# Eleven warm-up products instead of fifteen, a new order of loads and splits, and one split over three banks for heads 0 to 3

## The chip, the cores and the metric

The kernel runs on the 8 cores of one Trainium2 chip, as one program with its own data on each core. The metric is the device time in microseconds of the slowest core; a smaller time is better. A core computes 128 of the 1024 output positions and shares no data with the others.

## The reference

A block of a hybrid decoder with 1024 positions of 1024 channels and 16 learned meta tokens in front. In float32:

- `hn = rmsnorm(h)`, `proj = hn @ w_in`; its columns are split into q, k, v (8 heads of 64), forget logits (8), two conformer parts (256 each) and three parts of a short convolution (256 each).
- Attention: `softmax(q k^T / 8 + c_q - c_k) v` under a causal mask, where c is the cumulated sum of `log_sigmoid(f_logit + b_forget)`.
- Conformer: `a * sigmoid(gate)`, a causal depthwise convolution of 31 taps, layer norm over the channels, silu, a 256 x 256 projection. Short convolution: `b * conv3(c * u)`.
- `h = h + concat(attn, conf, sc) @ w_out`, then `h = h + relu(rmsnorm(h) @ w_mlp1)^2 @ w_mlp2` with 4096 hidden channels, and a last rmsnorm. The meta tokens are dropped.

## The kernel before, in words

**Split products.** TensorE multiplies operands of the type fp32r. To keep float32's precision each operand is held as a high part (a rounded copy, written by ScalarE) and a low part (operand minus high part, written by VectorE or GpSimd), and each product is three matmuls: high by high, high by low, low by high (`three`, L1415 to L1417). So every weight goes through three hands: a transfer from memory, a copy on ScalarE, a subtraction on VectorE. Each engine works through its own list in the order in which the code writes it, and waits at semaphores; these lists are the schedule, and they are written by hand.

**Stages.** First TensorE warms up (L1462) on a tile of ones while the first transfers arrive. Then the values of all 9 token tiles (116 tokens each) are formed, k by k for the first four tiles; the product of k = 1 needs `wv_lo` of k = 1. Then a ring of 19 entries `w_1` of 1024 columns (`stream(e)`: ScalarE at L633, VectorE at L984) feeds queries, the conformer, the short convolution and the keys (`keys(p, i)`: pair p, chunk i of 348 tokens). Two halves of `w_hi` and `w_lo` are in turn, so `stream(e)` on ScalarE waits until entry e - 2 has been used.

**Attention.** For each of 8 heads: `scores` into three banks, `row_max` (VectorE, L1229), `exp` (ScalarE, L792), `transpose_weights` (TensorE, L1625), which puts 3 x 384 columns back into three banks, then `weights_hi` (ScalarE, L801) and `weights_lo` (VectorE, L1236), and `weigh` (L1634). In the kernel before, each bank is split by an instruction of its own, so that ScalarE, VectorE and TensorE follow one another bank by bank. Keys go from `key_evac` (VectorE, L1176) to `key_hi` and `key_again` (ScalarE, L773, L775, L784) and `key_lo` (VectorE, L1185, L1187). `key_evac` also frees the bank of the chunk two places further in TensorE's list of small products.

**Second set of weights.** 36 entries `w_2` of 2048 columns (1 MB): 4 for the output projection, 32 for the hidden layer, in 6 slots. Entries 0 to 2 (`direct`) have buffers of their own; the others pass through 7 buffers (`raw2`). `split_hi2` (ScalarE, L885) and `split_lo2` (VectorE L1262, GpSimd L554 for entry 0) split them; `split_parts(m)` says which are split in halves. SyncE issues the loads in its list's order, each behind the semaphore that frees its buffer. The load of `h` (L518) waits for the transposes of head 7.

**The way to the hidden layer.** `project_out(m, halves, rows)` multiplies entry m; half 0 of all entries gives the first 512 channels, and `wo_done` then releases `residual(0)` on VectorE (L1350), which releases the transposes of h (`residual_by_channels`, L1715), those `hn_hi` (ScalarE, L929), those `gained_lo` (VectorE, L1356), those the first hidden group `mlp1(0)`. From there TensorE goes through 16 hidden half steps, each with two entries.

Of the kernel before, what the change touches and what calls it, by code (L numbers as in the profile page):

```python
# [25 lines left out]
P = 128  # L26
D = 1024
# [50 lines left out]
HALVED_E = K_E[1]  # L78
AUG_SET = 11
PT_BANKS = (2, 0, 1)  # L80
N_E = 19
# [6 lines left out]

WARM_UP = 15
DIRECT = 3  # L90
# [34 lines left out]
def build(nc, xt, x_own, par, consts, pad, w_v, w_1, w_2, g_fin, out):  # L125
    with ExitStack() as ctx:
# [289 lines left out]
        def split_parts(m):  # L416

            return [slice(D * f, D * (f + 1)) for f in range(2)] if m in (0, 2, 4, N_E2 - 1) else [slice(0, 2 * D)]

# [32 lines left out]
        def _(sp):  # L452
# [45 lines left out]

            sp.wait_ge(fill_done, FILL_NO[f"k{PAIRS - 1}c0"] + 1)
            load_2(3)  # L500
            sp.wait_ge(fill_done, FILL_NO[f"k{PAIRS - 1}c1"] + 1)
            load_direct(0)
            load_2(4)
            sp.wait_ge(fill_done, FILL_NO[f"k{PAIRS - 1}c2"] + 1)
# [118 lines left out]
        def _(act):  # L623
# [171 lines left out]
            def weights_hi(hd):  # L795

                for n, b in enumerate(PT_BANKS):
                    act.wait_ge(t_done, NC3 * hd + n + 1)
                    if hd and n == 0:
                        act.wait_ge(pv_done, hd)  # L800
                    nc.scalar.activation(pt[0:TW, 0, 3 * P * b:3 * P * (b + 1)], ps[0:TW, 3 * (hd % 2) + b, 0:3 * P], ACT.Copy).then_inc(pthi_done, 1)  # L801
# [43 lines left out]
            weights_hi(2)  # L845
            exp(3)

            key_hi(2, (1,))
# [4 lines left out]
            key_again(4)  # L853
            stream(15)
            normalized(0)
# [37 lines left out]
            for o in range(2):  # L893
                nc.scalar.activation(mix_hi[:, 4 + o, :], ps[:, bank("pw"), P * o:P * (o + 1)], ACT.Identity,
                                     bias=prm[:, B_PW + o:B_PW + o + 1]).then_inc(conf_hi, 1)
            key_hi(3, (1,))
            key_again(6)
# [4 lines left out]
            mixed_hi(1)  # L902
            split_hi2(0, slice(0, 1))
            key_again(7)
            stream(18)
            split_hi2(0, slice(1, 2))
# [74 lines left out]
        def _(dve):  # L981
# [249 lines left out]
            def weights_lo(hd):  # L1231

                for n, b in enumerate(PT_BANKS):
                    dve.wait_ge(pthi_done, NC3 * hd + n + 1)
                    c = slice(3 * P * b, 3 * P * (b + 1))
                    nc.vector.tensor_tensor(pt[0:TW, 1, c], ps[0:TW, 3 * (hd % 2) + b, 0:3 * P], pt[0:TW, 0, c].bitcast(F32),  # L1236
                                            ALU.subtract).then_inc(ptlo_done, 1)
# [52 lines left out]
            key_lo(2, (1,))  # L1290
            layer_norm()
            out_sum(2)
            stream(15)
            row_max(4)
            weights_lo(3)
# [28 lines left out]
            mixed_lo(1)  # L1324
            out_sum(5)
            row_max(6)
            stream(18)
            row_max(7)
# [22 lines left out]

            def gained_lo(i):

                for k in range(4 * i, 4 * i + 4):
                    dve.wait_ge(hhi_done, k - k % 2 + 2)
# [4 lines left out]
            split_lo2(4, slice(1, 2))  # L1360
            gained_lo(0)
            residual(1)
            split_lo2(5)
            gained_lo(1)
            split_lo2(6)
# [46 lines left out]
        def _(pe):  # L1412
# [274 lines left out]
            def project_out(m, halves, rows=range(2)):  # L1687
# [17 lines left out]
                if m == 3 and 1 in rows:  # L1705
                    ins.then_inc(wo_done, 1)
                elif 1 in halves and 1 in rows:
                    ins.then_inc(w2_used, 1)
# [29 lines left out]
            gather(3)  # L1738
            project_out(3, (0,))
            project_out(2, (1,), (1,))  # L1740
            residual_by_channels(0)
            project_out(3, (1,))
# [135 lines left out]
```

## Time and profile before

| | us |
|---|---|
| median of 3 runs | 290.39 (289.99 to 291.05) |
| the profiled execution's own time | 290.54 |
| its span on the slowest core, core 0 | 288.8 |
| spans of the eight cores | 282.2 to 288.8 |
| mean granted clock of TensorE, cores 0 to 3 | 0.951 to 0.957 |
| the same, cores 4 to 7 | 0.971 to 0.986 |
| busy on core 0: TensorE | 278.0 (96%) |
| VectorE | 225.8 (78%) |
| ScalarE | 196.0 (68%) |
| GpSimd | 70.5 (24%) |

TensorE is busy for nearly the whole span, so time is gained only where it waits or where its clock is low. The other engines' idle time counts only where it ends a wait of TensorE. Times in the rows below are microseconds from the start of the span of core 0 if no other core is named.

### The profile page before, as it was taken

What the parts mean: (1) busy time and instruction counts of PE and PEld (TensorE: products, weight loads), DVE (VectorE), ACT (ScalarE), POOL (GpSimd) and SP (SyncE); (2) the same over time, 40 slices, a digit from 0 to 9 for tenths busy, and PEclk for the clock granted to TensorE, in tenths of its full rate; (3) what the DMA queues carried; (4) which work ended last, traced back from release to release, by engine and by line L of the source; (5) the groups of instructions that cost most, each with busy time, mean ns of one, the idle gap of its engine ahead of it and who ended that gap; (6) DMA issues with size and microseconds to landing.
All of it is one profiled execution on the core that took longest, in us unless ns stands there. A gap on an engine that the chain in (4) does not pass through costs nothing.

```text
span 288.8 us, 4495 instructions; the slowest of 8 cores (282.2 to 288.8 us)
## 1 busy us (share of the span) xinstructions
PE 278.0 (96%) x1690; PEld 252.4 (87%) x1690; DVE 225.8 (78%) x309; ACT 196.0 (68%) x289; POOL 70.5 (24%) x121
## 2 busy tenths in 40 slices
PE   8999999999999999998999798999999999999992
PEld 8999998999999999997999686778888888888881
DVE  3689992669978997989768888999978594867814
ACT  3879944962335858549469898999959548495603
POOL 0000002034589888672031970000000000000000
PEclk9999997999999999999999999998888998898898
DMA  7999144054053220202479599999999999995001
GB/s 164 282 307 329 70 148 145 0 151 142 2 176 130 75 72 4 61 13 75 145 291 291 193 298 313 303 306 313 346 333 353 337 362 335 351 344 176 0 0 73
DMA packets 12021, 56.36 MB, mean 195 GB/s; under 512 B 1480, under 2 KB 2632, under 8 KB 7392
## 3 DMA queue, kind: packets, MB, share of 16 engines
q1 hardware_dynamic: 11856, 55.85, 58.7%
q8 instruction: 13, 0.21, 0.3%
q10 hardware_dynamic: 144, 0.24, 0.3%
q14 instruction: 8, 0.07, 0.1%
HBM read 55.55 MB, written 0.52 MB: 194 GB/s over the span
## 4 chain that ended last, share of the span: by engine, by line
PE 86%; DVE 5%; DMA 4%; ACT 3%; issue 2%; ACTq 0%; DVEq 0%
PE ps L1415 24%; PE ps L1416 23%; PE ps L1417 23%; PE ps L1517 4%; DMA h<-in_x_own 4%; PE ps L1462 2%; PE ps L1625 2%; PE ps L1518 2%; PE ps L1769 1%; PE ps L1634 1%; DVE w_lo L984 1%; PE ps L1611 1%; ACT w_hi L633 1%; PE ps L1615 1%; DVE slot L1262 1%
## 5 line engine op out<-in xcount | busy, mean ns | idle before, releaser
L1415 PE MATMUL ps<-wv_hi,x 128*116 128x256 f32 (+1 forms) x144 | 41.2, 286 | 0.0
L1417 PE MATMUL ps<-wv_hi,x 128*116 128x256 f32 (+1 forms) x144 | 40.7, 282 | 0.0
L1416 PE MATMUL ps<-wv_lo,x 128*116 128x256 f32 (+1 forms) x144 | 40.6, 282 | 0.0
L1262 DVE TENSOR_TENSOR slot<-raw_r,slot 128x2048 fp32r<-128x2048 f32 (+1 forms) x16 | 33.8, 2152 | 1.6 <-ACT slot L885 1.5
L1415 PE MATMUL ps<-x,w_hi 128*128 128x348 f32 x96 | 31.6, 329 | 0.6 <-DVE w_lo L984 0.6
L1416 PE MATMUL ps<-x,w_hi 128*128 128x348 f32 x96 | 30.9, 322 | 0.0
L1417 PE MATMUL ps<-x,w_lo 128*128 128x348 f32 x96 | 30.7, 320 | 0.0
L885 ACT ACTIVATE slot<-raw_r 128x2048 fp32r<-128x2048 f32 (+1 forms) x16 | 28.1, 1804 | 0.0
L1415 PE MATMUL ps<-slot,at_hi 128*128 128x512 f32 (+1 forms) x66 | 27.7, 420 | 0.0
L1415 PE MATMUL ps<-slot,hn_hi 128*128 128x512 f32 x64 | 26.9, 421 | 0.3 <-DVE hn_lo L1356 0.3
L1416 PE MATMUL ps<-slot,at_hi 128*128 128x512 f32 (+1 forms) x66 | 27.1, 410 | 0.0
L1417 PE MATMUL ps<-slot,at_lo 128*128 128x512 f32 (+1 forms) x66 | 27.1, 410 | 0.0
L1417 PE MATMUL ps<-slot,hn_lo 128*128 128x512 f32 x64 | 26.6, 416 | 0.0
L1416 PE MATMUL ps<-slot,hn_hi 128*128 128x512 f32 x64 | 26.5, 415 | 0.0
L633 ACT ACTIVATE w_hi<-raw 128x1024 fp32r<-128x1024 f32 (+1 forms) x19 | 19.6, 1037 | 9.5 <-PE ps L1518 4.1
L1415 PEld LDWEIGHTS ps<-wv_hi,x 128*116 128x116 f32 x144 | 25.7, 178 | 0.2
L1416 PEld LDWEIGHTS ps<-wv_lo,x 128*116 128x116 f32 x144 | 25.7, 178 | 0.1
L1417 PEld LDWEIGHTS ps<-wv_hi,x 128*116 128x116 f32 x144 | 25.6, 178 | 0.0
L1262 DVE TENSOR_TENSOR slot<-raw_x,slot 128x2048 fp32r<-128x2048 f32 (+1 forms) x11 | 22.8, 2091 | 2.4 <-ACT slot L885 2.4
L601 POOL TENSOR_TENSOR dw<-dw,conf 128x128 f32<-128x128 f32 x30 | 20.5, 683 | 2.3
L984 DVE TENSOR_TENSOR w_lo<-raw,w_hi 128x1024 fp32r<-128x1024 f32 (+1 forms) x16 | 19.4, 1226 | 1.8 <-ACT w_hi L633 1.5
L1262 DVE TENSOR_TENSOR slot<-raw_l,slot 128x2048 fp32r<-128x2048 f32 x8 | 18.0, 2285 | 2.2 <-ACT slot L885 2.2
(217 smaller groups left out, 706.8 us busy)
## 6 DMA issues: line engine op xcount, KB each, us to landing
raw_r<-in_w SPq DMA_DIRECT2D x15, 1024.0 KB, 11.2
raw_x<-in_w SPq DMA_DIRECT2D x10, 1024.0 KB, 10.4
raw<-in_w SPq DMA_DIRECT2D x19, 512.0 KB, 4.0
raw_l<-in_w SPq DMA_DIRECT2D x8, 1024.0 KB, 13.1
direct<-in_w SPq DMA_DIRECT2D x3, 1024.0 KB, 6.6
x_raw<-in_xt SPq DMA_DIRECT2D x8, 290.0 KB, 10.9
x_raw<-in_xt SPq DMA_DIRECT2D x7, 232.0 KB, 8.4
raw<-in_w_v SPq DMA_DIRECT2D x4, 260.0 KB, 7.0
```

The costliest lines, as they stand in the source:

```text
L601: nc.gpsimd.tensor_tensor(dw[:, 1, :], dw[:, 1, :] if k else prm[:, B_DW + 1:B_DW + 2].broadcast_to([P, P]), tap[:, k % 2, :], ALU.add).th ...
L633: nc.scalar.activation(w_hi[:, e % 2, c], raw[:, raw_slot(n), c], ACT.Copy).then_inc(ring_hi, 1)
L885: nc.scalar.activation(slot2[m % SLOT2][:, 0, c], source2(m)[:, c], ACT.Copy).then_inc(hi2_done, 1)
L984: return nc.vector.tensor_tensor(w_lo[:, e % 2, c], raw[:, raw_slot(WV + e), c], w_hi[:, e % 2, c].bitcast(F32), ALU.subtract)
L1262: nc.vector.tensor_tensor(t[:, 1, c], source2(m)[:, c], t[:, 0, c].bitcast(F32), ALU.subtract).then_inc(lo2_done, 1)
L1415: nc.tensor.matmul(dst, stat[0], mov[0], start=first, stop=False)
L1416: nc.tensor.matmul(dst, stat[0], mov[1], start=False, stop=False)
L1417: return nc.tensor.matmul(dst, stat[1], mov[0], start=False, stop=last)
L1462: nc.tensor.matmul(ps[:, 0, 0:P], ones[:, :], ones[:, :], start=True, stop=True)
L1517: nc.tensor.matmul(dst[:, 0:2 * n], w[0][:, c], tokens[:, :, k, :], start=k == 0, stop=False)
L1518: ins = nc.tensor.matmul(dst[:, 0:n], w[1][:, c], tokens[:, 0, k, :], start=False, stop=k == KT - 1)
L1625: ins = nc.tensor.transpose(ps[0:TW, 3 * s + b, P * (t % 3):P * (t % 3 + 1)], p32[:, s, TW * t:TW * (t + 1)], ident)
```

## The change

The warm-up has 11 products instead of 15. Heads 0 to 3 split their transposed weights with one instruction per engine over three banks instead of three. Entries 3 and 5 of the second set are split in halves. SyncE's list has direct(0) ahead of entry 3, and entry 3 waits for one key chunk more. `stream(15)` and `stream(18)` come earlier in ScalarE's and VectorE's lists, `layer_norm` later in VectorE's; the first half of `split_hi2(0)` comes earlier in ScalarE's. Around the residual, VectorE does the low parts of `hn` and entry 5 in smaller pieces by turns, and TensorE does `project_out(3, (0,))` in two rows with `project_out(2, (1,), (1,))` between them. The amount of arithmetic is the same but for the warm-up.

```diff
@@ -77,6 +77,7 @@
 PW_E = 14
 HALVED_E = K_E[1]
 AUG_SET = 11
+WHOLE = 4
 PT_BANKS = (2, 0, 1)
 N_E = 19
 WV = 4
@@ -86,7 +87,7 @@
 WO_K = [4, 5, 0, 1, 2, 6, 7, 3]
 
 
-WARM_UP = 15
+WARM_UP = 11
 DIRECT = 3
 POOL_RING = (6, 7, 14, 16)
 POOL_LO = (0,)
@@ -415,7 +416,7 @@
 
         def split_parts(m):
 
-            return [slice(D * f, D * (f + 1)) for f in range(2)] if m in (0, 2, 4, N_E2 - 1) else [slice(0, 2 * D)]
+            return [slice(D * f, D * (f + 1)) for f in range(2)] if m in (0, 2, 3, 4, 5, N_E2 - 1) else [slice(0, 2 * D)]
 
         def hi2_count(m, part):
 
@@ -496,10 +497,9 @@
             def load_direct(m):
                 sp.dma_start(direct[m][:, :], w_2[m]).then_inc(s_direct[m], 16)
 
-            sp.wait_ge(fill_done, FILL_NO[f"k{PAIRS - 1}c0"] + 1)
-            load_2(3)
             sp.wait_ge(fill_done, FILL_NO[f"k{PAIRS - 1}c1"] + 1)
             load_direct(0)
+            load_2(3)
             load_2(4)
             sp.wait_ge(fill_done, FILL_NO[f"k{PAIRS - 1}c2"] + 1)
             sp.wait_ge(sc_copied, 2)
@@ -794,6 +794,13 @@
 
             def weights_hi(hd):
 
+                if hd < WHOLE:
+                    act.wait_ge(t_done, NC3 * (hd + 1))
+                    if hd:
+                        act.wait_ge(pv_done, hd)
+                    s = hd % 2
+                    nc.scalar.activation(pt[0:TW, 0, :].rearrange("p (b c) -> p b c", b=NC3), ps[0:TW, 3 * s:3 * s + 3, 0:3 * P], ACT.Copy).then_inc(pthi_done, NC3)
+                    return
                 for n, b in enumerate(PT_BANKS):
                     act.wait_ge(t_done, NC3 * hd + n + 1)
                     if hd and n == 0:
@@ -844,6 +851,7 @@
             key_hi(2, (0,))
             weights_hi(2)
             exp(3)
+            stream(15)
 
             key_hi(2, (1,))
             act.wait_ge(ln_step, 3)
@@ -851,7 +859,6 @@
             act.wait_ge(ln_act, 1)
             nc.scalar.activation(ln_rstd[:, :], ln_log[:, :], ACT.Exp, scale=-0.5).then_inc(ln_act, 1)
             key_again(4)
-            stream(15)
             normalized(0)
             query_rows((6,))
             key_hi(2, (2,))
@@ -893,6 +900,7 @@
             for o in range(2):
                 nc.scalar.activation(mix_hi[:, 4 + o, :], ps[:, bank("pw"), P * o:P * (o + 1)], ACT.Identity,
                                      bias=prm[:, B_PW + o:B_PW + o + 1]).then_inc(conf_hi, 1)
+            split_hi2(0, slice(0, 1))
             key_hi(3, (1,))
             key_again(6)
             stream(17)
@@ -900,9 +908,8 @@
             normalized(1)
             key_hi(3, (2,))
             mixed_hi(1)
-            split_hi2(0, slice(0, 1))
+            stream(18)
             key_again(7)
-            stream(18)
             split_hi2(0, slice(1, 2))
             exp(6)
             exp(7)
@@ -1230,6 +1237,12 @@
 
             def weights_lo(hd):
 
+                if hd < WHOLE:
+                    dve.wait_ge(pthi_done, NC3 * (hd + 1))
+                    s = hd % 2
+                    hi, lo = (pt[0:TW, part, :].rearrange("p (b c) -> p b c", b=NC3) for part in range(2))
+                    nc.vector.tensor_tensor(lo, ps[0:TW, 3 * s:3 * s + 3, 0:3 * P], hi.bitcast(F32), ALU.subtract).then_inc(ptlo_done, NC3)
+                    return
                 for n, b in enumerate(PT_BANKS):
                     dve.wait_ge(pthi_done, NC3 * hd + n + 1)
                     c = slice(3 * P * b, 3 * P * (b + 1))
@@ -1288,9 +1301,9 @@
             key_evac(2, 2)
             norm_statistics()
             key_lo(2, (1,))
-            layer_norm()
             out_sum(2)
             stream(15)
+            layer_norm()
             row_max(4)
             weights_lo(3)
             mixed_lo(0)
@@ -1323,8 +1336,8 @@
             key_lo(3, (2,))
             mixed_lo(1)
             out_sum(5)
+            stream(18)
             row_max(6)
-            stream(18)
             row_max(7)
             short_lo(0)
             short_evac(1, 1)
@@ -1349,19 +1362,21 @@
                 dve.wait_ge(wo_done, i + 1)
                 nc.vector.tensor_tensor(h[:, HALF * i:HALF * (i + 1)], ps[:, 6 + i, :], h[:, HALF * i:HALF * (i + 1)], ALU.add).then_inc(h_done, 1)
 
-            def gained_lo(i):
-
-                for k in range(4 * i, 4 * i + 4):
+            def gained_lo(ks):
+
+                for k in ks:
                     dve.wait_ge(hhi_done, k - k % 2 + 2)
                     nc.vector.scalar_tensor_tensor(hn_lo[:, k, :], h_channels(k), prm[:, G2 + k:G2 + k + 1],
                                                    hn_hi[:, k, :].bitcast(F32), ALU.mult, ALU.subtract).then_inc(hlo_done, 1)
 
             residual(0)
             split_lo2(4, slice(1, 2))
-            gained_lo(0)
+            gained_lo(range(4))
             residual(1)
-            split_lo2(5)
-            gained_lo(1)
+            split_lo2(5, slice(0, 1))
+            gained_lo((4, 5))
+            split_lo2(5, slice(1, 2))
+            gained_lo((6, 7))
             split_lo2(6)
             dve.wait_ge(hstd_done, 1)
             nc.vector.reciprocal(h_rstd[:, 0:1], h_std[:, 0:1]).then_inc(hrstd_done, 1)
@@ -1704,6 +1719,8 @@
                         ins = three(ps[:, 6 + i, :], (mix_hi[:, k, :], mix_lo[:, k, :]), (w[:, 0, c], w[:, 1, c]), 2 * m + j == 0, 2 * m + j == KT - 1)
                 if m == 3 and 1 in rows:
                     ins.then_inc(wo_done, 1)
+                elif m == 3:
+                    pass
                 elif 1 in halves and 1 in rows:
                     ins.then_inc(w2_used, 1)
 
@@ -1736,8 +1753,9 @@
             fold_out(3)
             project_out(2, (1,), (0,))
             gather(3)
-            project_out(3, (0,))
+            project_out(3, (0,), (0,))
             project_out(2, (1,), (1,))
+            project_out(3, (0,), (1,))
             residual_by_channels(0)
             project_out(3, (1,))
```

## Rows read from the trace of the kernel before

**Rows 1.** The page's first line: busy us (share of the span) and instructions of TensorE
```profile
PE 278.0 (96%) x1690; PEld 252.4 (87%) x1690; DVE 225.8 (78%) x309; ACT 196.0 (68%) x289; POOL 70.5 (24%) x121
```

**Rows 2.** Who TensorE waited for: us in total, times, longest
```profile
PE ps L1517 <- DVE w_lo L984: 2.0, 1, 2.0
PE ps L1415 <- DVE w_lo L984: 0.6, 1, 0.6
PE ps L1415 <- DVE slot L1262: 0.6, 1, 0.6
PE ps L1415 <- DVE hn_lo L1356: 0.3, 1, 0.3
```

**Rows 3.** The view of the cores: span and mean granted clock of core 3
```profile
core 3: 287.6 us, clock 0.957
```

**Rows 4.** Windows, cores 0, 2: length; busy PE, PEld, DVE, ACT, POOL; clock; DMA; GB/s
```profile
46.00:51.00 5.00, 5.00 (x20) 4.02 (x20) 1.86 (x5) 3.04 (x5) 1.68 (x11) 0.66 0.14 53
...
161.50:165.00 3.50, 3.50 (x18) 3.31 (x17) 1.93 (x5) 2.53 (x6) 3.11 (x7) 0.53 0.42 84
```

**Rows 5.** Order of time, the first 10 us, TensorE and VectorE
```profile
1.10 6.16 PE L1462 MATMUL ps<-ones 128*128 128x128 f32 x30 [1.10 <-DVE ones L1015]
...
9.28 0.70 DVE L1027 TENSOR_TENSOR wv_lo<-raw,wv_hi 128x520 fp32r<-128x520 f32 x1 [0.69 <-ACT wv_hi L670]
...
10.04 0.38 PE L1415 MATMUL ps<-wv_hi,x 128*116 128x256 f32 x1
```

**Rows 6.** Order of time, one head's softmax and the weights of head 0
```profile
102.86 1.24 DVE L1229 TENSOR_REDUCE nmax<-ps 128x1 f32<-128x1044 f32 x1
...
104.12 1.14 ACT L792 ACTIVATE p<-ps,nmax 128x1044 f32<-128x1044 f32 x1 [0.67 <-DVE nmax L1229]
...
109.35 1.49 DVE L1236 TENSOR_TENSOR pt<-ps,pt 116x384 fp32r<-116x384 f32 x3
...
110.40 1.21 PE L1634 MATMUL ps<-pt,v_sp 116*128 116x256 f32 x9
```

**Rows 7.** Order of time, entry 15 on ScalarE and VectorE
```profile
131.28 1.04 ACT L633 ACTIVATE w_hi<-raw 128x1024 fp32r<-128x1024 f32 x1
...
132.35 1.23 DVE L984 TENSOR_TENSOR w_lo<-raw,w_hi 128x1024 fp32r<-128x1024 f32 x1 [0.52 <-ACT w_hi L633]
```

**Rows 8.** Order of time, 150 to 164 us, four engines
```profile
150.70 0.49 ACT L773 ACTIVATE k_ev<-k 64x348 fp32r<-64x348 f32 x1 [1.73 <-DVE k L1176]
...
158.15 1.23 DVE L1229 TENSOR_REDUCE nmax<-ps 128x1 f32<-128x1044 f32 x1
159.47 1.82 DVE L984 TENSOR_TENSOR w_lo<-raw,w_hi 128x1024 fp32r<-128x1024 f32 x1
...
160.53 3.48 POOL L554 TENSOR_TENSOR slot<-direct,slot 128x256 fp32r<-128x256 f32 x4 [0.32 <-ACT slot L885]
...
163.34 1.15 PE L1625 MATMUL ps<-const_sb,p 128*116 128x128 f32 x9
```

**Rows 9.** Instructions on the tile direct: its loads' time to landing
```profile
L497 SPq DMA_DIRECT2D direct<-in_w x3: 328/328/433, 142.9 to 150.5; - x3
...
DMA to landing us min/median/max: 6.5/6.6/9.5
```

**Rows 10.** Order of time, 166 to 189 us, VectorE and TensorE
```profile
166.96 3.83 DVE L1262 TENSOR_TENSOR slot<-direct,slot 128x2048 fp32r<-128x2048 f32 x2 [1.08 <-ACT slot L885]
...
169.50 0.48 PE L1415 MATMUL ps<-slot,mix_hi 128*128 128x512 f32 x1
...
179.97 0.66 PE L1715 MATMUL ps<-const_sb,h 128*128 128x128 f32 x4 [0.40 <-DVE h L1350]
...
188.54 0.50 PE L1415 MATMUL ps<-slot,hn_hi 128*128 128x512 f32 x1
```

**Rows 11.** The chain that ended last: start, us, what
```profile
168.26 10.93 DMA h<-in_x_own
```

**Rows 12.** Windows, core 0, from `out_sum(7)` to the end of slot 6
```profile
174.68:188.48 13.80, 12.50 (x58) 9.15 (x56) 12.61 (x18) 12.12 (x21) 0.00 (x0) 1.00 0.96 309
```

## The prediction

> **What bounds the kernel now.** I read the page's first line of engines, then who TensorE waited for, then the spans of the cores with their clock, and last the order of time around each wait. TensorE is busy for 278.0 of 288.8 us [rows 1]. What can be won ahead of the last 7 us is its listed waits: 2.0 us for `w_lo`, 0.6 for `w_lo`, 0.6 for `slot`, 0.3 for `hn_lo` [rows 2], with the 0.4 for `h` further down 3.9 us in all, 1.3% of the span. All end before 186 us; in the eight hidden groups behind them TensorE waits for nobody, so what is won ahead of 186 us is kept. The second thing is the clock: core 0 is the longest; core 3, whose mean clock is the highest of its die, is 1.2 us shorter [rows 3]. Core 0 had 0.66 of the clock at 46 to 51 us, core 2 had 0.53 at 161.5 to 165, right behind the 2.0 us wait [rows 4]; 1.0 is 2.4 GHz, and 0.5 is 1.2.
>
> The profiled execution took 290.54 us, 1.74 more than its span of 288.8. The median of the runs is 290.39, so a sum made on the span has 1.59 us added to compare with the median. A change of 0.5% (1.45 us) is about what a measurement of this kernel tells from no change.
>
> **Warm-up, 15 to 11.** Thirty records take 6.16 us, 0.41 for one product; four less end the warm-up at some 5.6. The first value product could start near 5.9 instead of 7.01. But the 24 products of k = 0 end at 9.98 and the next, at 10.04, needs `wv_lo` for k = 1, subtracted at 9.28 for 0.70 us, so until 9.98, behind a transfer [rows 5]. That moment doesn't move: the 1.1 us turn into a wait. I take 0. Bounds: a gain of 0.1; for a loss, the clock not rising in time, below.
>
> **Heads 0 to 3 in one instruction.** Three VectorE subtractions of 384 columns take 1.49 us together. The nearest rows of one instruction over three banks are ScalarE's exponential, 1.14 for 1044 columns, and VectorE's maximum, 1.24 [rows 6]. For 1152 columns that gives about 1.25 and 1.35 as estimates. VectorE wins 0.1 per head, but VectorE and TensorE no longer start behind the first bank. The traced order leaves heads 1 to 3 over 0.5 us of room before their products. Head 0 doesn't: its subtractions run from 109.35 and its products start at 110.40 on the first third; with one subtraction they start at 110.70 [rows 6]. I take a third of these 0.3 us as covered, since the next scores wait for a key part of their own. Cost +0.2; bounds 0 and 0.5.
>
> **`stream(15)` earlier.** Now ScalarE rounds it at 131.28 behind a key copy and the norm's two small steps, and VectorE subtracts at 132.35, to 133.6, behind `layer_norm` [rows 7]. Moved ahead, ScalarE does it as soon as `keys(2, 2)` is done, over a microsecond before it is wanted; VectorE comes to it right after `out_sum(2)`, near 131.8, and is done near 133.0. TensorE then follows 0.6 earlier than now. The key copy behind the rounding is 0.5 later, about the room that its readers have; `layer_norm` is wanted only 4 us later. VectorE still comes to `key_evac(3, 0)` at about the old moment, which holds the next key chunk, so I take 0.5 of the 0.6. With head 0: −0.3 so far. Bounds 0 and −0.6.
>
> **Direct load first, `split_hi2(0, 0)` earlier, `stream(18)` earlier.** This is the large one. TensorE stands at 159.5 because ScalarE rounds half of slot 0 and copies the key before it rounds entry 18, and VectorE takes `row_max(6)` (158.15) ahead of the subtraction (159.47, 1.82 us) [rows 8]. Afterwards the half split fits into ScalarE's idle 1.73 us before 150.70, entry 18 is rounded in the place of that half, VectorE subtracts at 158.15 to 159.4, and the 2.0 us wait is gone. What is late next: `row_max(6)` moves behind, ends at 160.6, `exp(6)` at 161.8, and the transposes of head 6, which now start at 163.34 [rows 8] and could start at 161.4, start at 161.9. So +0.5 is given back: net −1.45.
>
> The row of the subtraction shows one thing more: 1.82 us where the same form takes 1.23 at 132.35, while GpSimd's four pieces from 160.53, take 3.48, 0.87 each, [rows 7, 8]. The Trainium skill (SBUF — State Buffer, "Who interferes with whom") says that a VectorE operation with both inputs in SBUF and a GpSimd operation exclude each other for a whole instruction; the trace agrees in this pair. By that rule the GpSimd half split that now falls near 150 to 153 can hold VectorE's key subtraction for up to one piece, 0.9 us, where the sum without it has none.
>
> The load: direct(0) is issued at 142.9 and lands, if it is the quickest of the three, 6.5 us later, 149.4 [rows 9]. Both key chunks are 0.3 earlier in the changed kernel, so it lands near 149.1 if the two loads now behind it don't slow it. The key copy at 150.4 then waits 0 to 0.1 us.
>
> **Behind the weights of head 6.** TensorE comes to `project_out(1)` 1.75 us earlier, but slot 1's low part hangs on ScalarE (`exp(7)`, weights, copy) and VectorE (from 166.96), which win only 0.8 to 1.0: from 169.50 to about 168.15 [rows 10], +0.4. The wait of 0.6 for slot 3 goes, since it is split in halves. `wo_done` now comes after `project_out(2, 1, 1)`, so nothing covers `residual(0)`, some 0.8 us from the landing of `h` to its transposes [rows 10, 11]: +0.5 beyond the 0.4 us waited for `h` now. Is `h` there? It is issued at the end of head 7's transposes, 168.26, and lands 10.93 later; that becomes 1.7 earlier, and the two loads ahead of it, which wait for the last short product, just ahead of 163.34, become 2.3 earlier, so it lands near 177.2 and is wanted at 177.8. The transposes of `h` go from 179.97 to about 178.6 (−1.4).
>
> **The last bound is VectorE.** The 0.3 us for `hn_lo` goes with slot 5 in halves, and TensorE alone would reach the second hidden group near 186.7. But it needs slot 6, whose subtraction VectorE ends at 188.48; TensorE starts at 188.54 [rows 10]. From `out_sum(7)` to there VectorE is busy 12.61 of 13.8 us [rows 12]; two more instructions cost 0.2. It wins 1.0 from its earlier start and smaller idle time, and the 0.3 of before; slot 6 is done near 187.2. **Sum on the path: −1.3 us**; bounds −0.6 (h late, VectorE held by GpSimd) and −1.8 (VectorE not binding).
>
> **Clock.** With the 2.0 us wait gone I expect the drop at 160 to 165 to go on the cores that have it. A core without any drop is 0.5 to 1.2 us shorter [rows 3], but core 0's drop lies at 47, where nothing changes, and can fall on any core. I credit −0.4. Total −1.7: 290.39 − 1.7 = **288.7 us**.
>
> **Rivals.**
> A, waits and clock both go whole: −1.8 and −1.2, 287.4. For it: core 2's half clock sits exactly behind the wait. Against: slot 6 has no slack. Chance 0.17.
> B, given back: VectorE is held by GpSimd and `h` is late, so the path wins 0.6 and the clock nothing: 289.8. For it: VectorE's 12.61 us in 13.8. Chance 0.28.
> C, slower: direct(0) shares its queue's transfer time with the two loads behind it and lands late; ScalarE, in order, holds `key_hi(3, 1)` behind it, and through it `scores(6)`. It decides from about 151.5; at the 9.5 us of the slowest of these three loads [rows 9] it lands at 152.1, the copy ends 153.2 and the keys are 2.8 late, 0.5 of that hidden. That is 2.3 lost against 1.3 won, and the pause costs 0.9 of clock: 292.3. Against: it is first in the queue. Chance 0.07.
> D, the shorter warm-up lets the clock rise late: at half speed the 24 products at 0.12 take 5.8 us from 5.9, so k = 1 starts 1.6 after 10.04, and all but 0.1 of the gain is lost: 290.3. The Trainium skill (TensorE: Matmul & The Clock Gate, Part 1) has the clock halved by default and released by sustained activity. That the pauses in the first 10 us are too much for this isn't seen in these rows. Chance 0.08.
> The forecast itself has 0.40.
>
> **Numbers.** Faster by over 0.5%: all of A, 0.35 of my own 0.40 as it lies near the limit, and a little of B: 0.54. Slower by over 0.5%: C and a mishap of clock, 0.08. Same: 0.38. The range takes in A and B and leaves out C and half of D: 287.2 to 290.5.
>
> **What would show it.** Right: the 2.0 and 0.62 us waits for `w_lo` gone; the transposes of head 6 waiting some 0.5 for `exp`; `wv_lo` waited for about 1.1 at 9 us; the wait for `slot` back at the second hidden group, 0.3 to 0.6; no core at half clock near 162. Wrong: a ScalarE wait for `direct` of over 1 us; more than 0.5 at `weigh(0)`; half clock after 7.5 us; h waited for over 1 us.

## The result and the profile after

The changed kernel takes **288.44 us** (median of 5 runs, 288.29 to 288.90); the kernel before took 291.05 in as many on the same chip (289.99 to 291.52). The ratio is 0.9914, with a 95% interval of 0.9894 to 0.9934: faster by 0.9%. This comparison and those further down leave out runs in which the cores of one die had a lower clock than the others and took over 1% longer; the profiled execution of the kernel before is such a run (cores 0 to 3), so single stages are compared below on cores at full clock as well. The profiled execution took 288.9 us, its span on the slowest core, now core 7, is 287.1.

The page's first line answers to [rows 1]. Eight products are missing (the warm-up) and so are six instructions each on VectorE and ScalarE:

```profile
PE 275.6 (96%) x1682; PEld 249.8 (87%) x1682; DVE 224.9 (78%) x303; ACT 196.1 (68%) x283; POOL 70.5 (25%) x121
```

Who TensorE waited for on core 7, in total, times and longest, answers to [rows 2]:

```profile
PE ps L1430 <- DVE wv_lo L1034: 1.1, 1, 1.1
PE ps L1430 <- DVE slot L1275: 1.0, 2, 0.8
PE ps L1732 <- DVE h L1363: 0.9, 1, 0.9
PE ps L1430 <- DVE normed L1230: 0.8, 1, 0.8
...
PE ps L1640 <- ACT p L792: 0.3, 1, 0.3
PE ps L1649 <- DVE pt L1244: 0.2, 1, 0.2
```

Both waits for `w_lo` are gone, 2.6 us. In their place stand `normed` (0.8, which no step of the prediction has), 0.9 for `h` (it was 0.4), a larger one for `slot` (0.8 for 0.6), 0.3 for `exp(6)`, and the 1.1 of the warm-up. Where each begins is seen in the order of time of core 7 (start, us, engine, line, operation; in brackets the idle time before and what ended it). It answers to [rows 5 to 8, 10]:

```profile
5.83 0.35 PE L1430 MATMUL ps<-wv_hi,x 128*116 128x256 f32 x1 [0.65 <-DVE x L1030]
...
9.99 0.37 PE L1430 MATMUL ps<-wv_hi,x 128*116 128x256 f32 x1 [1.06 <-DVE wv_lo L1034]
...
126.83 1.11 ACT L802 ACTIVATE pt<-ps 116x1152 fp32r<-116x1152 f32 x1
...
128.17 1.36 DVE L1244 TENSOR_TENSOR pt<-ps,pt 116x1152 fp32r<-116x1152 f32 x1
...
130.60 1.06 ACT L633 ACTIVATE w_hi<-raw 128x1024 fp32r<-128x1024 f32 x1 [1.55 <-PE ps L1592]
...
132.07 0.52 DVE L1192 TENSOR_TENSOR k_ev<-k,k_ev 64x348 fp32r<-64x348 f32 x1 [0.54 <-ACT k_ev L773]
...
133.02 1.56 DVE L991 TENSOR_TENSOR w_lo<-raw,w_hi 128x1024 fp32r<-128x1024 f32 x1
...
134.50 0.53 DVE L1230 TENSOR_SCALAR normed<-ps,ln_mv,ln_rstd 128x256 f32<-128x256 f32 x1
...
135.09 0.42 PE L1430 MATMUL ps<-x,w_hi 128*128 128x348 f32 x1 [0.78 <-DVE normed L1230]
...
150.27 1.07 ACT L892 ACTIVATE slot<-direct 128x1024 fp32r<-128x1024 f32 x1
...
151.82 3.09 POOL L554 TENSOR_TENSOR slot<-direct,slot 128x256 fp32r<-128x256 f32 x4
...
152.64 0.98 DVE L1192 TENSOR_TENSOR k_ev<-k,k_ev 64x348 fp32r<-64x348 f32 x1 [0.62 <-ACT k_ev L773]
...
159.63 1.22 DVE L991 TENSOR_TENSOR w_lo<-raw,w_hi 128x1024 fp32r<-128x1024 f32 x1
...
160.76 2.39 DVE L1236 TENSOR_REDUCE nmax<-ps 128x1 f32<-128x1044 f32 x2
...
162.04 1.13 ACT L792 ACTIVATE p<-ps,nmax 128x1044 f32<-128x1044 f32 x1 [1.17 <-DVE nmax L1236]
...
163.31 0.54 PE L1640 MATMUL ps<-const_sb,p 128*116 128x128 f32 x3 [0.27 <-ACT p L792]
...
179.07 0.69 DVE L1363 TENSOR_TENSOR h<-ps,h 128x512 f32<-128x512 f32 x1 [0.42 <-PE ps L1432]
...
179.82 0.66 PE L1732 MATMUL ps<-const_sb,h 128*128 128x128 f32 x4 [0.85 <-DVE h L1363]
...
186.58 2.28 DVE L1275 TENSOR_TENSOR slot<-raw_r,slot 128x2048 fp32r<-128x2048 f32 x1
...
188.92 0.50 PE L1430 MATMUL ps<-slot,hn_hi 128*128 128x512 f32 x1 [0.79 <-DVE slot L1275]
```

At 135.09 the reader sees the missed step: `w_lo` of entry 15 ends at 134.58, but the key product waits for `normed`, which is written 0.45 later. At 152.64 VectorE's key subtraction takes 0.98 us inside GpSimd's four pieces; the same form takes 0.52 at 132.07. At 179.07 VectorE waits for TensorE, not for the load of `h`: the residual has nothing beside it. On cores 0, 2 and 5 of the same execution the load of `h` ends VectorE's wait instead, and TensorE waits 1.17, 1.09 and 1.04 us.

**The clock.** Windows of core 2, the same as in [rows 4] (length; busy PE, PEld, DVE, ACT, POOL; clock; DMA; GB/s):

```profile
46.00:51.00 5.00, 5.00 (x20) 4.00 (x20) 1.86 (x5) 3.05 (x5) 1.69 (x11) 0.66 0.27 75
161.50:165.00 3.50, 3.24 (x19) 2.58 (x19) 3.01 (x7) 3.50 (x8) 2.62 (x6) 1.00 1.03 403
```

No core falls to half clock near 162 now, while four did before (1, 2, 6, 7). The fall near 47 has moved to cores 2, 5 and 7; before it was on core 0.

**The span of 288.8 and that of 287.1, by stage.** Core 0 before and core 7 after; each stage runs from the first product of its kind to that of the next:

```
                                        before   after
start to the sums of squares              44.6    46.0
to the first softmax transposes           61.0    61.1
to the convolution's transposes           22.9    22.9
to the transposes of h                    51.5    49.8
to the first hidden transposes            14.5    14.8
hidden stage, to its last transposes      76.7    75.4
rest                                      17.7    17.1
```

The changed path is the fourth and fifth line together: 65.95 to 64.56, **-1.4**. Core 0 has 0.4 more of it than cores 3 and 5 of the same execution (65.6 and 65.5), in part as `h` came late there; against these two, the change is worth **-1.0**. The 1.3 us of the hidden stage are no work of the change. In both executions the chip granted 0.81 of the clock for parts of that stage, in other places and lengths; on the later chips there was no such thing, and the stage took 70.5 to 70.7 us in every kernel. The 1.4 us lost at the start are most likely of the same sort: core 7 had 0.81 of the clock from 19.5 us for 11.2 us and from 41.9 for 4.5, and no core had that before. So the 2.6 us between the two medians cannot all be laid to the code, and the experiments go by stages.

### The profile page after: what moved, and what is told of

It reads as the page before. It is cut to its first block, busy times and chain, and to the rows that moved or that the text cites. A ratio compares the mean times of both kernels' runs of the same rounds, so it can differ in the third digit from the quotient of the medians.

```text
span 287.1 us, 4472 instructions; the slowest of 8 cores (283.9 to 287.1 us)
## 1 busy us (share of the span) xinstructions
PE 275.6 (96%) x1682; PEld 249.8 (87%) x1682; DVE 224.9 (78%) x303; ACT 196.1 (68%) x283; POOL 70.5 (25%) x121
## 4 chain that ended last, share of the span: by engine, by line
PE 78%; DVE 13%; ACT 3%; issue 2%; DMA 2%; SPq 0%; DVEq 0%; ACTq 0%
PE ps L1430 23%; PE ps L1431 22%; PE ps L1432 22%; PE ps L1532 3%; DVE w_lo L991 2%; DMA raw<-in_w_v 2%; DVE slot L1275 2%; PE ps L1649 2%; PE ps L1787 1%; DVE nmax L1236 1%; PE ps L1533 1%; PE ps L1640 1%; DVE k_ev L1192 1%; DVE k_od L1194 1%; PE ps L1514 1%
## 5 line engine op out<-in xcount | busy, mean ns | idle before, releaser
L1430 PE MATMUL ps<-wv_hi,x 128*116 128x256 f32 (+1 forms) x144 | 42.0, 292 | 1.7 <-DVE wv_lo L1034 1.1
L1432 PE MATMUL ps<-wv_hi,x 128*116 128x256 f32 (+1 forms) x144 | 41.5, 288 | 0.0
L1431 PE MATMUL ps<-wv_lo,x 128*116 128x256 f32 (+1 forms) x144 | 41.5, 288 | 0.0
L1430 PEld LDWEIGHTS ps<-wv_hi,x 128*116 128x116 f32 x144 | 26.7, 185 | 2.1 <-DVE wv_lo L1034 1.3
L1430 PE MATMUL ps<-slot,hn_hi 128*128 128x512 f32 x64 | 26.2, 409 | 0.8 <-DVE slot L1275 0.8
L1431 PEld LDWEIGHTS ps<-wv_lo,x 128*116 128x116 f32 x144 | 26.7, 186 | 0.1
L1432 PEld LDWEIGHTS ps<-wv_hi,x 128*116 128x116 f32 x144 | 26.7, 185 | 0.0
L1432 PE MATMUL ps<-slot,hn_lo 128*128 128x512 f32 x64 | 25.9, 404 | 0.0
L1431 PE MATMUL ps<-slot,hn_hi 128*128 128x512 f32 x64 | 25.8, 403 | 0.0
L1275 DVE TENSOR_TENSOR slot<-raw_x,slot 128x2048 fp32r<-128x2048 f32 (+1 forms) x12 | 22.9, 1931 | 2.2 <-ACT slot L892 2.2
## 6 DMA issues: line engine op xcount, KB each, us to landing
raw_x<-in_w SPq DMA_DIRECT2D x10, 1024.0 KB, 11.7
```

What stands on the lines that cost most here:

```text
L1275: nc.vector.tensor_tensor(t[:, 1, c], source2(m)[:, c], t[:, 0, c].bitcast(F32), ALU.subtract).then_inc(lo2_done, 1)
L1430: nc.tensor.matmul(dst, stat[0], mov[0], start=first, stop=False)
L1431: nc.tensor.matmul(dst, stat[0], mov[1], start=False, stop=False)
L1432: return nc.tensor.matmul(dst, stat[1], mov[0], start=False, stop=last)
```

## The experiments

They ran on three further chips in three groups (the first four kernels, the next four, the last four), each beside the kernel before, which took 285.69, 286.13 and 285.69 us there (medians). As a run's time is that of the slowest of 8 cores, and each core has its own late transfers and clock, a difference of 1 us hardly shows in it. So three measures stand side by side. The path is the time from the convolution's transposes to the first hidden transposes, on the core where it is shortest. On the others half clock makes it longer, or a late load of `h`, which alone makes up to 2.0 us. Falls are the cores with half clock between 160 and 167 us, of 8. The core median is over all cores of all comparable runs (56 to 176 values).

```
kernel           median   ratio [95%]                 path   falls  core median
before           285.69 to 286.13                     65.5     4    282.2-282.4
changed_again    285.46   1.001  [0.9969, 1.005]      64.5     0    281.1
warm15           285.52   0.9988 [0.996, 1.0015]      64.6     0    280.6
before_warm11    286.29   1.0003 [0.9984, 1.0021]     65.5     6    282.4
no_queue18       286.86   1.0029 [1.0009, 1.0049]     65.7     3    282.9
before_queue18   284.67   0.9953 [0.9934, 0.9973]     64.1     0    280.0
bank_by_bank     284.74   0.9961 [0.9918, 1.0003]     64.4     0    280.3
no_queue15       285.10   0.998  [0.9945, 1.0014]     64.9     0    281.1
no_residual      284.60   0.9948 [0.9925, 0.9971]     63.9     0    280.8
warm15_slot6     284.43   0.9959 [0.9903, 1.0015]     64.1     0    280.4
before_residual  286.72   1.0026 [0.9981, 1.0071]     65.9     6    282.5
kept_parts       283.87   0.9943 [0.9911, 0.9976]     63.8     0    280.0
kept_parts_slot6 283.97   0.9944 [0.9919, 0.9969]     63.6     0    280.0
```

(The row of before: path and falls from the profile shown ahead of the prediction. The ratio is the comparison's own, with its interval, and not the quotient of two medians.)

**The warm-up, both ways.** In the changed kernel back to 15, in the kernel before down to 11:

```diff
-WARM_UP = 11
+WARM_UP = 15
```

> The changed kernel with 15 warm-up products again, all else as changed. My theory (the shorter warm-up wins nothing, since the products of k = 1 wait for `wv_lo` until 10.0 us either way, and it leaves pauses in the first 10 us behind which the clock of some cores rises late or falls back): ratio to the kernel before 0.985 to 0.991, and no core at half clock between 7.5 and 40 us. Rival (the shorter warm-up is part of the gain, 1.1 us): 0.995. Rival (it is indifferent, the half clock at the head is chance): the same 0.991, and late or fallen clocks here too.

> The kernel before with 11 warm-up products alone. My theory: nothing gained on an undisturbed core, the conv transposes start at 126.9 to 127.7 us on it as before, and one to three of the eight cores are 1 to 2.5 us late at them through their clock: ratio 1.000 to 1.006. Rival (1.1 us won at the head): 0.996.

Measured: over the 56 cores profiled with 11 products the sums of squares begin at 45.2 us in the median, over the 56 with 15 at 45.0, so nothing is gained, and the ratio of before_warm11 is 1.0003. Six of its eight cores fall to half clock near 162, as others do with the wait for entry 18 in place. Its clock rose by 7.5 us on all cores; three cores begin the sums at 45.9 to 46.4, but not by their clock. The ratio of warm15, 0.9988, lies above all that was expected (0.985 to 0.995): on these chips the changed kernel gains next to nothing on the slowest core, with 11 or with 15. Over all profiles the clock first rose later than 7.5 us on 3 of 56 cores with 11 products (10.4 to 10.6 us, in the changed kernel's profile, no_queue18 and bank_by_bank), and on 0 of 56 with 15. A fourth core with 11 (core 5 of the changed kernel's profile) waited 1.91 us for `x` until 7.50 and had half clock again from 8.3 to 11.7. Four against none is a hint and no proof.

**The entry-18 part undone, and alone.** In the changed kernel, with the new order of loads left in place:

```diff
-            split_hi2(0, slice(0, 1))
             key_hi(3, (1,))
...
-            stream(18)
+            split_hi2(0, slice(0, 1))
             key_again(7)
+            stream(18)
...
-            stream(18)
             row_max(6)
+            stream(18)
```

before_queue18 makes the opposite edit in the kernel before, with direct(0) ahead of entry 3 as in the change, and nothing else.

> The changed kernel with entry 18 and the first half of slot 0 back in their old places on ScalarE and VectorE; the load order stays changed. My theory (this is the large part: the wait of 2.0 us, and with it the half clock behind 160 us): the 2.0 us wait for `w_lo` is back, about half of the cores drop to half clock near 160 to 162, ratio 0.998 to 1.002. Rival (the gain is in the steps round the residual): 0.993. From the conv transposes to the first transposes of hidden activations, 64.5 to 65.0 us in the changed kernel, this gives 65.5 to 67 by my theory, 65 by the rival.

> The kernel before with that part alone: entry 18 and the first half of slot 0 earlier, the direct load first. My theory: the 2.0 us wait gone, 0.3 to 0.5 back as a wait for `exp`, no half clock at 160 to 165; VectorE's queue up to slot 6 wins only part: ratio 0.992 to 0.996. Rival (VectorE's queue up to slot 6 takes all of it back, since the residual's steps are as before): 0.999, with a wait of 1.5 us for `slot` or `hn_lo`.

Measured: undone, the path is 65.7, 1.2 longer; alone, it is 64.1 where 65.5 was, 1.4 shorter. Who TensorE waited for in no_queue18, core 7:

```profile
PE ps L1532 <- DVE w_lo L991: 2.0, 1, 2.0
...
PE ps L1732 <- DVE h L1363: 0.9, 1, 0.9
PE ps L1430 <- DVE slot L1275: 0.8, 1, 0.8
PE ps L1430 <- DVE normed L1230: 0.8, 1, 0.8
```

The 2.0 are back and nothing else has moved. In before_queue18, core 3, they are gone, with 0.3 for `exp(6)` in their place, and the waits of the kernel before stand:

```profile
PE ps L1414 <- DVE w_lo L983: 0.6, 1, 0.6
PE ps L1414 <- DVE slot L1261: 0.5, 2, 0.3
PE ps L1414 <- DVE hn_lo L1355: 0.3, 1, 0.3
PE ps L1624 <- ACT p L791: 0.3, 1, 0.3
...
PE ps L1714 <- DVE h L1349: 0.2, 1, 0.2
```

The clock goes with the wait. No_queue18, core 2: the end of the wait, and the window behind it.

```profile
160.31 0.36 PE L1532 MATMUL ps<-x_sc,w_hi 128*128 128x260 f32 x1 [1.98 <-DVE w_lo L991]
```

```profile
161.00:165.00 4.00, 4.00 (x23) 3.90 (x23) 2.27 (x6) 2.44 (x5) 3.69 (x7) 0.59 0.58 133
```

The four kernels that have the wait of 2.0 us show 19 falls on 32 cores (on one of the 32 the wait was 1.39, without a fall); the ten that have not show none on 80. Each fall makes that core's path 1.2 to 1.5 us longer. This part alone takes 2.4 us off the core median.

The same is seen a second time, before the transposes of `h`, where TensorE waits long if the load of `h` is late. Changed_again, core 0, VectorE and TensorE, and the window behind:

```profile
179.09 0.69 DVE L1363 TENSOR_TENSOR h<-ps,h 128x512 f32<-128x512 f32 x1 [1.77 <-DMA h<-in_x_own]
```

```profile
179.84 0.65 PE L1732 MATMUL ps<-const_sb,h 128*128 128x128 f32 x4 [2.20 <-DVE h L1363]
```

```profile
180.60:184.00 3.40, 3.40 (x10) 2.62 (x9) 2.53 (x7) 2.87 (x5) 0.00 (x0) 0.50 1.00 318
```

Of the 112 cores of all fourteen profiles, 9 waited there for 1.9 to 2.8 us, and 8 of them had half clock near 180; the other 103 waited 0.2 to 1.7 us, and none had it. Such a core was the slowest one in five of the profiles (changed_again, warm15, no_queue18, no_queue15, warm15_slot6).

**Bank by bank again.**

```diff
-WHOLE = 4
+WHOLE = 0
```

> The changed kernel with heads 0 to 3 split bank by bank as before. My theory (one instruction costs 0.2 us at head 0, where TensorE can't start on the first bank, and wins nothing elsewhere): the 0.2 us wait for `pt` is gone, the time from the first weights' transposes (head 0) to the conv transposes is 0.1 to 0.3 us shorter, ratio to the changed kernel 0.999, which no time can tell. Rival (fewer instructions relieve VectorE and the change wins there): 0.5 us longer over the same stretch.

Measured: TensorE's wait of 0.2 for `pt` is gone, but the stage in which it lies is 22.9 us as before, where 0.1 to 0.3 less was expected. The path is 0.1 shorter bank by bank (64.40 for 64.54), and again 0.1 in kept_parts against no_residual (63.77 for 63.91), so the one instruction costs some 0.1 us, behind the stage of head 0. On ScalarE it takes 1.11 us where three take 1.22, on VectorE 1.36 for 1.49.

**The entry-15 part undone** (`stream(15)` and `layer_norm` back at their old places):

```diff
             exp(3)
-            stream(15)
...
             key_again(4)
+            stream(15)
...
+            layer_norm()
             out_sum(2)
             stream(15)
-            layer_norm()
```

> The changed kernel with entry 15 and `layer_norm` back in their old places. What I missed: the chunk keys(3, 0) needs the bank that `layer_norm` reads, so it waits for both `w_lo` of entry 15 and `normed`, and the order of the two on VectorE gives nothing. My theory now: from the conv transposes to the start of keys(3, 0) 5.0 us in the changed kernel, 5.1 to 5.3 here; the edit is worth 0.0 to 0.2 us. Rival (my prediction's 0.5 us): 5.5 or more.

Measured: the path is 64.9, 0.3 to 0.4 longer (the products of `keys(3, 0)` come 0.2 later, as expected; where the rest arises was not traced). Core 7 in order of time, VectorE and TensorE:

```profile
131.93 0.54 DVE L1230 TENSOR_SCALAR normed<-ps,ln_mv,ln_rstd 128x256 f32<-128x256 f32 x1
...
133.36 1.23 DVE L991 TENSOR_TENSOR w_lo<-raw,w_hi 128x1024 fp32r<-128x1024 f32 x1 [0.49 <-ACT w_hi L633]
```

```profile
134.73 0.40 PE L1430 MATMUL ps<-x,w_hi 128*128 128x348 f32 x1 [0.62 <-DVE w_lo L991]
```

Counted from the convolution's transposes (129.48 here, 130.06 in the changed kernel's profile): `w_lo` ends at 5.11 and the products start at 5.25; in the changed kernel `w_lo` ends at 4.52, 0.59 earlier, but `normed` at 4.97, and the products start at 5.03. Of 0.59 us won, 0.22 arrive there. The reason is in the list of small products: `keys(3, 0)` stands two places behind the layer norm's transposes and writes the bank that `normed` reads (`bank_read` asks for `ln_step` 4). It always waited for both; as long as `normed` came first, only `w_lo` showed.

**The residual's steps taken out, and alone.** In the changed kernel:

```diff
-... if m in (0, 2, 3, 4, 5, N_E2 - 1) else ...
+... if m in (0, 2, 4, N_E2 - 1) else ...
...
-            split_lo2(5, slice(0, 1))
-            gained_lo((4, 5))
-            split_lo2(5, slice(1, 2))
-            gained_lo((6, 7))
+            split_lo2(5)
+            gained_lo(range(4, 8))
...
-            project_out(3, (0,), (0,))
+            project_out(3, (0,))
             project_out(2, (1,), (1,))
-            project_out(3, (0,), (1,))
```

before_residual puts just these steps into the kernel before.

> The changed kernel with entries 3 and 5 whole again, and the old order round the residual on VectorE and TensorE. My theory (VectorE's queue up to slot 6 is the bound, and these steps only move waits ahead of it, at most 0.3 us of its idle time): the waits for slot 3 and `hn_lo` are back, 0.6 and 0.3, the wait at slot 6 shrinks from 0.8 to 0.3 or less, sum from the conv transposes to the first hidden transposes 64.6 to 65.2; ratio 0.991 to 0.993. Rival (the halves are what let the gain through): 65.8 or more.

> The kernel before with the residual's steps alone (entries 3 and 5 in halves, the new order on VectorE and TensorE). Theory now (they cost: TensorE stands longer for `residual(0)`, VectorE does slot 6 later relative to it): first transposes of h to first hidden transposes 14.8 us instead of 14.3, and from the conv transposes to those of h 51.3 to 51.7, so no gain anywhere; median over core spans 0.3 to 0.8 us above before; ratio 1.001 to 1.004. Rival (the loss shows only together with the earlier entry 18): 14.3 and ratio 1.000.

Measured: without them the path is 63.9, shorter by 0.6 and not longer; alone they make it 65.9 for 65.5. Both expectations of no_residual, mine (64.6 to 65.2) and the rival's (65.8), lie on the wrong side. Up to the transposes of `h` it is 49.6 without the steps and 49.7 with; behind them 14.3 and 14.8. No_residual, core 7, VectorE and TensorE:

```profile
176.22 0.69 DVE L1363 TENSOR_TENSOR h<-ps,h 128x512 f32<-128x512 f32 x1 [0.28 <-PE ps L1430]
...
183.19 2.28 DVE L1275 TENSOR_TENSOR slot<-raw_r,slot 128x2048 fp32r<-128x2048 f32 x1
```

```profile
176.96 0.66 PE L1730 MATMUL ps<-const_sb,h 128*128 128x128 f32 x4 [0.16 <-DVE h L1363]
...
182.55 0.50 PE L1428 MATMUL ps<-slot,hn_hi 128*128 128x512 f32 x1 [0.32 <-DVE hn_lo L1369]
```

The residual begins 0.74 and 0.75 ahead of the transposes in the two kernels, but here TensorE does other products meanwhile and waits 0.16, where it waits 0.85 in the changed one. From the transposes on, VectorE is the engine that counts: it has slot 6 ready 8.5 us after their start (183.19 + 2.28 - 176.96), in the changed kernel 9.0 (186.58 + 2.28 - 179.82), as two short subtractions and their waits for `hn_hi` stand in the place of one long one. At slot 6 TensorE no longer waits, where it waited 0.8 (the 0.3 to 0.6 for a slot that stand in no_residual are for slot 3, whole again). What the steps win (the wait for `hn_lo`) they give back twice. They also put TensorE's 0.7 us of other products behind the transposes of `h` instead of ahead of them, so its wait there is 0.85 instead of 0.16, and longer by as much where `h` is late. That brings more cores near the 2 us behind which half clock was seen: 7 of 64 cores with the steps had it near 180, 1 of 48 without. That this is why the slowest core gains less with the steps (0.9959 to 1.001 with the wait for entry 18 gone, 0.9943 to 0.9953 without the steps) fits, and is not shown.

**Slot 6 in halves**, in the changed kernel with 15 warm-up products:

```diff
-... if m in (0, 2, 3, 4, 5, N_E2 - 1) else ...
+... if m in (0, 2, 3, 4, 5, 6, N_E2 - 1) else ...
```

> The changed kernel with 15 warm-up products and entry 6 split in halves too. My theory (TensorE waits 0.8 us at the second hidden group for the whole of slot 6, and half of it is done 1.1 us earlier): that wait is gone, the hidden stage starts 0.6 to 0.8 us earlier, and the clocks at the head are as with 15: ratio to before 0.982 to 0.988. Rival (VectorE is the bound there, so the wait comes back at slot 7 or 8): the same as with 15 alone, with a wait for a later slot.

Measured: 64.1 for 64.6, the wait for `slot` 0.3 at most; 0.5 is won where 0.6 to 0.8 was expected, and the ratio, 0.9959, is above the range given. It confirms what ended the wait at 188.92. Core 4 waited 2.77 us for `h`, had half clock from 181 on for 6.8 us and was the slowest of its run.

**The changed kernel once more, unaltered, and the best parts together** (kept_parts: the changed kernel with `WARM_UP = 15`, `WHOLE = 0` and the three edits of no_residual; kept_parts_slot6: entry 6 in halves as well).

> The changed kernel, unaltered, for a comparison beside the others. Ratio to before 0.991 to 0.997 if it is like the kernel with 15 warm-up products; a median over all core spans 1.5 to 2.0 us below the one of the kernel before, and from the conv transposes to the first hidden transposes 64.5 us on undisturbed cores.

> The changed kernel without its three parts that I hold to give nothing or to cost: 15 warm-up products, heads bank by bank, the old steps round the residual; entries 15 and 18, the first half of slot 0 and the load order stay changed. Theory: conv transposes to first hidden transposes 63.9 us; median over core spans 0.6 to 1.2 us below the changed kernel's; ratio 0.990 to 0.994. Rival (the parts cover one another, and without them the waits return): the same as the changed kernel.

> The last kernel with entry 6 in halves too. Theory: the wait at slot 6 is 0.3 us or less there, so halves win 0.1 to 0.3 us: 63.7 from the conv transposes to the first hidden ones. Rival: an instruction more on VectorE takes it back, 63.9.

Measured: changed_again gives 1.001, with 0.997 to 1.005: on this chip the change can't be told from none by the slowest core, though the path is 64.5 again and the core median, 281.1, is 1.1 below that of the kernel before on this chip (282.2). Both are less than was expected (0.991 to 0.997, and 1.5 to 2.0). Its profile shows half clock on core 0 near 47 and near 181. Kept_parts is faster than the kernel before by 0.57% (0.24 to 0.89), with a path of 63.8; its core median is 1.1 below that of changed_again. With slot 6 in halves the path is 0.2 shorter, and the time doesn't show it. What TensorE still waits for in kept_parts, core 5:

```profile
PE ps L1428 <- DVE normed L1230: 0.8, 1, 0.8
PE ps L1428 <- DVE slot L1275: 0.5, 2, 0.3
PE ps L1428 <- DVE x L1030: 0.4, 1, 0.4
PE ps L1428 <- DVE hn_lo L1369: 0.3, 1, 0.3
PE ps L1638 <- ACT p L792: 0.3, 1, 0.3
PE ps L1730 <- DVE h L1363: 0.2, 1, 0.2
```

## Why the prediction came out, and where it didn't

The time, 288.44 for 288.7, is right, and so is the reason that carries most of it, the wait for entry 18. Four of its steps are not: one instruction over three banks, `stream(15)`, the residual's steps, and `h` being there in time. That the time came so near is in part luck, as the sum below shows.

**Warm-up, 0 gained: right.** The wait for `wv_lo` is 1.06 and ends at 9.99, where 1.1 and 9.98 were written (core 7; the transfers differ from core to core). Rival D, the late rise, happened on core 6 of the changed kernel's profile, at 10.4 us: its products took 0.22 us apiece until then instead of 0.12, and the sums of squares began at 47.5, 1.5 behind core 7, which had the same 0.81 of the clock. On core 5 the clock rose at 4.8 and fell again from 8.3 to 11.7. Half clock after 7.5 us was named as a sign of being wrong, and it came on these two cores. So D's mechanism exists, on single cores, and the time of the slowest core didn't come out as D.

**One instruction over three banks, +0.2: too much.** The durations (1.11 and 1.36 for 1.25 and 1.35) are near, and the wait of 0.2 is there, but bank_by_bank has a path only 0.1 shorter, and the stage of head 0 takes the same. Where the 0.2 are given back was not traced.

**`stream(15)`, -0.5: this step failed.** It took the wait for one on `w_lo` alone and said that `layer_norm` is wanted only 4 us later. Its reader is, but its bank is wanted at once. The subtraction did come 0.59 earlier; 0.22 of it reached the products, and 0.4 at most the path, where 0.5 was booked. A second cause in the same row: `w_lo` took 1.56 us, not 1.23, beside a GpSimd copy.

**Entry 18, -1.45: right.** -1.4 alone and -1.2 within the change. TensorE waits 0.3 for `exp(6)` where 0.5 was expected. On core 7 ScalarE had no wait for direct(0) at 150.27; on cores 0, 2 and 5 of the same execution it had 0.99, 0.42 and 0.98, and on single cores of four later profiles 1.08 to 1.72, which is the sign that was named for rival C. Only the longest of these, on core 0 of bank_by_bank, shows at TensorE (0.56 at 154.0), so C occurred in its mechanism on single cores and not in its price. The GpSimd half split does hold the key subtraction: 0.98 for 0.52. The Trainium skill (SBUF — State Buffer, "Who interferes with whom") has the two exclude each other for a whole instruction; the trace agrees, with 0.46 us here. Whether that reaches the path was not separated.

**The residual's steps, booked as gains: this step failed in sign.** The +0.5 for the uncovered residual came out (0.85 for 0.4), though the 0.4 of core 0 was already a late `h`: on cores where `h` was there it went from 0.16 to 0.85. And the wait for the second hidden group was foretold as 0.3 to 0.6 and is 0.79. But the prediction took the uncovered time as the price of a gain behind it, and there is none: splitting slot 5 in turns makes VectorE, which it had named as the last bound, later for slot 6. It should have asked what the two extra instructions and their waits do to that engine: 0.5 us, not 0.2. All of it costs 0.4 to 0.6.

**`h` in time: this step failed on some cores.** The prediction had `h` land 0.6 before it is wanted, and named a wait of over 1 us as a sign of being wrong. In the changed kernel's profile three cores of eight had 1.04 to 1.17, and on the later chips it reached 2.77, with half clock behind it. The load took 10.0 us on core 7 (10.93 was written), but 12.0 to 12.8 on the cores of all profiles that waited 2.2 or more. With entry 18 earlier, TensorE wants `h` earlier too; this is the part of rival B that did occur.

**The sum, -1.3:** from core 0 before to core 7 after the path measured -1.4, on the shortest cores -1.0 (65.5 to 64.5), both near the sum, by errors that cancel. On the shortest cores it is -1.5 up to the transposes of `h` (51.3 to 49.8) for the -1.4 foretold, and +0.5 behind them (14.3 to 14.8) for +0.1.

**The clock, -0.4: right in kind, its size open.** The fall behind the wait is gone on every core, and it came on 19 of 32 with it. Worth on a core that has it: 1.2 to 1.5. The core median of before_queue18 fell by 2.4, 1.0 more than its path; what of this reaches the slowest core was not separated. The Trainium skill (TensorE: Matmul & The Clock Gate, Part 1) has the clock halved by default and released by sustained activity; the trace agrees as far as that half clock follows an idle time of 2.0 us, and does not when that is 0.3. The falls near 47 to 50 have no idle time of TensorE ahead of them, and what brings them stays open. They stayed, on any core, as was said; they cost 1.5 (61.0 for 59.4 in their stage) and set the slowest core of several runs.

So of the 2.0 to 2.6 us on the first chip, 1.0 to 1.4 is the path, some is the clock at 162, and the rest comes from what differs between executions. What share the last has stays open. Rival B, the gain given back, fits the slowest core's times on the last chip (1.001), and there the slowest core of the profile had waited 2.20 for `h`; it does not fit the stages of the other cores or the core medians. The chance of 0.38 for "same" was not too large.

## What to carry to other kernels

When a step is moved behind another, look not only at who reads its result but at what it holds: a bank or buffer that it reads may be wanted long before its output is. A wait of some 2 us on TensorE is worth more than its length, as half clock followed it on 19 of 32 cores at one place and on 8 of 9 at another; ten kernels with 0.3 or less in the first place had none. So when a wait is closed, look at what the next one hangs on: here it is the load of `h`, which is short of time on some cores only and doesn't show on the core that one reads first. Moves that split work finer on the engine that is last in the chain (here VectorE ahead of slot 6) need the sum over that engine, and each part of a mixed change its own run: of the five parts here one brought nothing, one cost 0.1, and one cost a third of what the best one won.

## What the runs showed of the hardware

- Half clock within 0.3 to 1.8 us of the moment at which TensorE resumed from an idle 2.0 us near 160: 19 of 32 cores of the kernels with that wait (one of them had 1.39, and no fall), 0 of 80 without. It cost 1.2 to 1.5 us.
- Half clock near 180: on 8 of the 9 cores on which TensorE waited 1.9 to 2.8 us before the transposes of `h`, on none of the 103 others (0.2 to 1.7 us). The stage behind took 1.0 to 2.8 us longer. Three other idle times of 1.8 to 1.9 us, at 7.0, 10.9 and 33.0 us, had no half clock behind them, and the one of 1.91 at 7.5 had.
- Half clock beginning at 47 to 50 us: on 25 of 112 cores, not the same ones each time, with no idle time of TensorE in the 5 us ahead of it; it costs 1.5. The cause is open.
- 0.81 of the clock: on the first chip in the hidden stage of all cores, 15 us at a time on cores 0 to 3, beginning within 1.4 us of each other on the four of them (each from its own start), and in the changed kernel's profile from 19.3 and 19.5 us on cores 6 and 7 alone. On the three later chips the hidden stage never showed it: 70.5 to 70.7 us for 72.6 to 76.8.
- VectorE beside GpSimd: 0.98 us for 0.52 (64 x 348), 1.56 for 1.23 (128 x 1024), 1.82 for 1.23 in [rows 8].
